# Cached keys and values of the decoder trunk issued from GpSimd's queue instead of SyncE's

**Profile.** One profiled execution on the slowest core, in us unless ns is written; L12 is line 12 of the kernel. 1 busy time (PEld: TensorE's weight loads), 2 busy tenths in 40 slices (PEclk: granted clock), 3 DMA queues, 4 the chain that ended last, 5 costly groups with the idle time before them and its releaser, 6 DMA issues.

```text
span 1680.6 us, 24103 instructions
## 1 busy us (share of the span) xinstructions
PE 1577.4 (94%) x9946; PEld 776.7 (46%) x9946; DVE 504.7 (30%) x1213; ACT 352.0 (21%) x709; POOL 33.6 (2%) x54
## 2 busy tenths in 40 slices
PE   5999898999999999999899998989999999999986
PEld 3676554564333333333257665556433333333322
DVE  2353666650001001010144537765300100100113
ACT  2121254331110111011032114533310111011101
POOL 2000100010000000000000000001000000000000
PEclk9999999899999999999999999999999999999999
DMA  9984699998999999999997658996699999999993
GB/s 389 417 330 153 231 344 377 340 398 335 419 420 419 420 419 420 419 420 420 420 382 284 241 182 289 384 376 264 284 420 420 420 420 420 419 420 420 420 420 160
DMA packets 116263, 611.53 MB, mean 364 GB/s; under 512 B 13362, under 2 KB 15539, under 8 KB 53299
## 3 DMA queue, kind: packets, MB, share of 16 engines
q1 hardware_dynamic: 113442, 597.87, 88.9%
q0 software_dynamic: 2704, 12.03, 1.8%
HBM read 604.04 MB, written 5.81 MB: 363 GB/s over the span
## 4 chain that ended last, share of the span: by engine, by line
PE 75%; DMA 11%; DVE 6%; SPq 3%; ACT 2%; issue 1%; DVEq 0%; POOL 0%; ACTq 0%
PE PS L1258 35%; PE PS L751 10%; DMA big<-in_w_gate 3%; PE PS L1190 3%; DMA ring<-in_w_down 3%; DMA ring<-in_pool_kv 3%; PE PS L1182 3%; PE PS L653 3%; SPq L546 3%; PE PS L1198 3%; PE PS L698 2%; PE PS L1118 2%; PE PS L1222 2%; DVE big L1760 2%; DMA ring<-in_w_ada 2%
## 5 line engine op out<-in xcount | busy, mean ns | idle before, releaser
L1258 PE MATMUL PS<-ring,big 128*64 128x512 f32 x2304 | 510.7, 595 | 16.3 <-DMA ring<-in_w_down 6.9
L1258 PEld LDWEIGHTS PS<-ring,big 128*64 128x64 f32 x2304 | 162.5, 137 | 334.4 <-issue 333.9
L1405 ACT ACTIVATE big<-PS 128x1024 f32<-128x1024 f32 (+5 forms) x226 | 133.2, 612 | 751.5 <-PE PS L1258 325.8
L751 PE MATMUL PS<-mT,ring 128*128 128x320 f32 x768 | 218.2, 436 | 0.0
L1258 PE MATMUL PS<-cst,big 128*64 128x512 f32 x384 | 170.2, 594 | 6.0 <-DMA big<-in_w_gate 3.2
L1760 DVE TENSOR_TENSOR big<-big,PS 128x512 f32<-128x512 f32 (+4 forms) x60 | 38.0, 633 | 456.1 <-PE PS L1258 355.3
L1258 PE MATMUL PS<-big 128*64 128x512 f32 x384 | 170.1, 595 | 0.0
L751 PEld LDWEIGHTS PS<-mT,ring 128*128 128x128 f32 x768 | 142.8, 191 | 57.3 <-issue 2.4
L1258 PEld LDWEIGHTS PS<-cst,big 128*64 128x64 f32 x384 | 50.6, 136 | 74.1 <-issue 70.5
L2306 DVE COPY big<-PS 128x512 f32<-128x512 f32 x16 | 11.1, 692 | 211.7 <-PE PS L1198 211.7
L698 PE MATMUL PS<-ring,cT 128*32 128x128 f32 x1536 | 52.5, 295 | 18.6 <-DMA ring<-in_w_ada 15.9
(11 more groups left out here) (309 smaller groups left out, 1394.4 us busy)
## 6 DMA issues: line engine op xcount, KB each, us to landing
ring<-in_w_up SPq DMA_DIRECT2D x128, 1024.0 KB, 22.3
ring<-in_w_down SPq DMA_DIRECT2D x92, 1024.0 KB, 26.1
ring<-in_pool_kv SPq DMA_DIRECT2D x256, 256.0 KB, 7.4
ring<-in_w_gate SPq DMA_DIRECT2D x64, 1024.0 KB, 22.9
ring<-in_w_ada SPq DMA_DIRECT2D x48, 1024.0 KB, 14.6
cst<-in_w_gate SPq DMA_DIRECT2D x32, 1024.0 KB, 19.8
big<-in_w_gate SPq DMA_DIRECT2D x32, 1024.0 KB, 22.0
ring<-in_w_in SPq DMA_DIRECT2D x24, 1024.0 KB, 5.3
```

The source lines that it names most:

```text
L751: i = mm(PS[:, c % 2, 0:T], in_block(j)[:, k, m * 128:(m + 1) * 128], mT[:, k, :], start=(k == 0), stop=(k == 7))
L1258: i = mm(PS[SLOTS * x:SLOTS * x + SLOTS, out_bank + half, :], stationary(k, x), w, start=(k == 0), stop=(k == steps - 1))
L1405: return nc.scalar.activation(out, in_, ACT.Copy)
```

**Old kernel.**

| what | value |
|---|---|
| median of three runs | 1678.35 us |
| profiled execution, its own time | 1682.37 us |
| its span | 1680.6 us |
| TensorE busy | 1577.4 us (94%) |
| VectorE, ScalarE, GpSimd busy | 504.7, 352.0, 33.6 us |
| SyncE's queue | 597.87 MB, 88.9% of 16 engines |
| GpSimd's queue (software) | 12.03 MB, 1.8% |
| mean rate over the span | 364 GB/s |

**Computes.**

```python
# mixer A: dilated window attention over the cached keys and values (2048 rows per sequence)
k_all = jnp.concatenate([win_k, ak], axis=1)
v_all = jnp.concatenate([win_v, av], axis=1)
branches = [dilated_gather_attn(aq, k_all, v_all, win_k.shape[1], dil, win // dil) for win, dil in A_PATTERNS]
o_a = merge_by_denominator(branches)
# mixer C: stick-breaking attention over paged keys and values (16 pages of 128 rows per sequence)
k_past = cache_sb_k[l][page_table].reshape(db, past_len, C_HEADS, HEAD_DIM)
o_c = stick_breaking(cq, concat(k_past, ck), concat(v_past, cv), past_len, p['b_sb'])
# all mixers, then the output projection
mixed = jnp.concatenate([o_a, o_b, o_c, o_d], axis=-1) @ p['w_out']
```

**Patch.** Keys, values and the last side block are issued by GpSimd, between its own stores, with the same waits as before (the wait for `pre_T` is the one that stands there already); pages, weights and the other side blocks stay with SyncE.

```diff
-                  ("w_in", 6), ("pages", 2), ("window", 0), ("w_in", 7), ("w_in", 8), ("w_in", 9), ("window", 1), ("w_in", 10), ("w_in", 11)]
+                  ("w_in", 6), ("pages", 2), ("w_in", 7), ("w_in", 8), ("w_in", 9), ("w_in", 10), ("w_in", 11)]
...
                 load_pages(l, 2, numbers, 0)
-                load_keys(l, 2)
                 load_side(l, 0)
                 for b in range(2, DB):
-                    load_values(l, b)
-                    if b + 1 < DB:
-                        load_keys(l, b + 1)
                     load_side(l, b - 1)
                     load_pages(l, b, numbers, 1)
                     if b + 1 < DB:
                         numbers = page_numbers(b + 1)
                         load_pages(l, b + 1, numbers, 0)
-                sp.wait_ge(sem["a_rows_mm"], DB * l + DB - 1)
-                sp.dma_start(last_side, w_side[l, DB - 1]).then_inc(window_full[0], 16)
...
                 dma(cv_o[l], tail, sem["scans_landed"])
+                load_keys(l, 0)
+                load_values(l, 0)
                 pool.wait_ge(sem["mixer_final"], 2 * l + 1)
                 dma(ssm_o[l, :, 0, :], D.stp[:, 3, :], sem["scans_landed"])
                 dma(ssm_o[l, :, 1:9, :], D.st0, sem["scans_landed"])
+                load_keys(l, 1)
+                load_values(l, 1)
...
+            def load_keys(l, b):
+
+                if b == 1:
+                    pool.wait_ge(sem["gla_scores_masked"], l + 1)
+                    pool.wait_ge(sem["scans_landed"], l * SCANS + SCANS)
+                elif b > 1:
+                    pool.wait_ge(sem["a_scores_mm"], 8 * l + b - 1)
+                dma(seq.window[b % 2][:, 0:2560], windows[l, b, :, 0:2560], keys_full[b % 2])
+
+            def load_values(l, b):
+
+                if b > 1:
+                    pool.wait_ge(sem["a_rows_mm"], 8 * l + b - 1)
+                for r, at, src in (...):
+                    dma(seq.window[b % 2][r, at], windows[l, b, r, src], window_full[b % 2])
...
                 tokens_out(l, vC, sv_p, sv_s, outputs)
+                for b in range(2, DB):
+                    load_values(l, b)
+                    if b + 1 < DB:
+                        load_keys(l, b + 1)
+                pool.wait_ge(sem["a_rows_mm"], DB * l + DB - 1)
+                dma(last_side, w_side[l, DB - 1], window_full[0])
                 pool.wait_ge(outputs, OUTS * (l + 1))
...
                 window_tokens(l)
+                load_keys(l, 2)
                 page_tokens(l)
```

More of the change, by code:

```diff
@@ L566, in load_pair @@
                         sp.dma_start(ring3(slot, 4)[:, 3:4], w_down[l, NE - 2 + x][:, 3:4]).then_inc(sem["side_full"], 16)
[L568 to L585, removed]
             def load_side(l, c):
@@ L607, in _ @@
                         load("w_ada", l, j, w_ada[l, j])
-                    elif kind == "window":
-                        load_keys(l, j)
-                        load_values(l, j)
                     else:
@@ L2488, in stage_a @@
                 dma(gla_o[l, :, 1:9, :], G.st0, sem["states_landed"])
+            def load_keys(l, b):
[8 more added lines that the diff above has]
+                    pool.wait_ge(sem["a_rows_mm"], 8 * l + b - 1)
+                for r, at, src in ((slice(0, 128), slice(2560, 4864), slice(2560, 4864)), (slice(0, 64), slice(4864, 5120), slice(4864, 5120)),
+                                   (slice(64, 128), slice(5120, 5376), slice(4864, 5120))):
+                    dma(seq.window[b % 2][r, at], windows[l, b, r, src], window_full[b % 2])
             def tokens_out(l, buf, p, s, landed):
```

**Effect.** New time over old: 1.0058, so slower.

| | median | range |
|---|---|---|
| before (6 runs) | 1678.64 us | 1677.44 to 1683.11 us |
| after (6 runs) | 1686.24 us | 1683.15 to 1696.55 us |
| ratio | 1.0058 | 95% interval 1.0040 to 1.0076 |

The change makes the kernel slower by 0.58%, some 8 to 10 us; the interval lies clear of 1. The profiled execution has a span of 1688.0 us where the one of before had 1680.6 us: 7.4 us more. TensorE was busy 1575.0 us (1577.4 before), so its idle time grew from 103.2 to 113.0 us, by 9.8 us.

The account below looks back on a forecast made before the run. The prediction took DMA transfers to set the pace where the eight sequences are attended to. It summed 1678.35 + 3.5 (lost order) - 1 (less idle time of the engines) = 1680.9 us, range 1667 to 1694 us.

Parts of the forecast that it names:

- The transfers set the pace of the sequence steps, and no byte goes away: Where the eight sequences are attended to: DMA engines full at 372 to 391 GB/s, 7.08 MB or 18.8 us per sequence.
- Taking four issues per step from SyncE brings nothing: Between two bursts of pages: SyncE loses 1.78 us and 0.59 us of issues, not the limit, counted as 0.
- The projections ahead don't gain: Projections ahead of the sequences: no idle time of TensorE there is put down to weights; no term in the sum.
- What is lost is order: Sequence steps: GpSimd issues windows sooner, sharing the engines with pages TensorE needs first; +3.5 us in two layers.
- only the eighth sequence's values can get ahead of pages that TensorE still waits for: End of each layer's sequences: last awaited pages are the seventh's; only the eighth's values, 1.31 MB or 3.5 us, can pass.
- Half of a transfer gets ahead: Eighth sequence's values: half of their 3.5 us gets ahead of awaited pages, in two layers, +3.5 us.
- the 1 us to be given back where windows no longer queue behind pages: Sequence steps: a little less idle time of the DMA engines, an estimated gain of 1 us.
- The most that could be won, 25.1 us,: TensorE's idle time on pages, both layers: 25.1 us at most, only if two queues together carry more than one did.
- The slower way, 1692 us by a whole window of 7 us pushed ahead in each layer: Sequence steps: large window rows push pages back by a whole window, 2.62 MB or 7 us, in each layer: 1692 us.

**Why the prediction was right or wrong.**

The main cause first. In a queue of their own, the keys and values of a sequence (its window) no longer stand behind the pages that TensorE needs first. They are issued as soon as their buffer is free, and while both queues had work the windows took some 85% of the bytes. The pages come late, and TensorE's idle time on them rises from 11.7 to 20.6 us. With GpSimd told to hold the windows back until those pages have landed, the idle time is 10.9 us and the kernel's ratio to before 1.0003 (interval 0.9990 to 1.0017), where the change had 1.0058. That the order is the cause is shown by this; how much of the loss comes from the size of the windows' packets is not. Packets of 4,096 bytes in place of 9,216 and 10,240 brought the windows' share down to some 70%, yet that kernel took 1697.8 us, a ratio of 1.0109, with costs of its own in transfer time and in GpSimd.

The prediction was 1680.9 us with a range of 1667 to 1694 us. The measured 1686.24 us lies inside, but it is a clear loss of 0.58%, while the likeliest time stood for almost no change. The range held a gain of 0.7% as well as a loss of 0.9%, so it is little to have met it; the chance of a loss of over 0.3%, 0.37, was the largest of the three, but barely. Point by point:

- **The transfers set the pace of the sequence steps, and no byte goes away.** Right for the rate, 381 to 389 GB/s after and 372 to 391 GB/s before in the same stretches, and for later steps, of some 18.5 us each. It is not so for the first ones: before the change, sequence 3 of layer 1, counted from 0, followed 16 us on the one before, TensorE had no wait for pages, and its pages had landed 2.3 us before they were needed. With the change they landed some 9 us later.
- **Taking four issues per step from SyncE brings nothing.** Right as far as can be measured: with the order kept by a wait, where SyncE no longer issues them either, the ratio to before is 1.0003.
- **The projections ahead don't gain.** Right: with only the first two windows of each layer in GpSimd's queue, the ratio was 0.9995 (0.9980 to 1.0009).
- **What is lost is order.** Right in kind, and shown. The term was mis-sized: +3.5 us was reckoned, and TensorE's waits on pages alone grew by 8.9 us.
- **The step that failed: only the eighth sequence's values can get ahead of pages that TensorE still waits for.** It looked at the end of the stage. But windows pass pages early on as well: sequence 3 of 0 to 7, which had not waited in either layer, waited 4.96 us in layer 0 and 7.00 us in layer 1. The engines being full throughout doesn't repair this: in layer 1, sequence 3 started 7.3 us late and sequence 7 still 7.4 us.
- **Half of a transfer gets ahead.** Wrong as well. The half was given no reason; the packets went about one for one, and the windows took about 0.35 of 0.41 MB in a microsecond.
- **Two smaller terms.** One was left out: TensorE restarted at the lower clock after such a wait, and the sixteen matmuls behind the 7.00 us took 3.64 us, not 1.92 us. The other, the 1 us to be given back where windows no longer queue behind pages, did not show. With the order kept the ratio was 1.0003, and its interval of some 2 us either way is too wide to settle a term of 1 us.
- **The most that could be won, 25.1 us,** was read from a row that adds the idle time of weight loads to that of matmuls. The matmuls alone had 11.7 us, so the ceiling was less than half of what was written.
- **The slower way, 1692 us by a whole window of 7 us pushed ahead in each layer,** was close in layer 1: one wait was 7.00 us, and from sequence 0 to 7 the layer took 124.0 us instead of 116.8 us. The waits didn't simply add up, as sequences 4 and 5 then didn't wait at all, where they had waited 0.39 and 3.22 us. Layer 0 lost less, an estimated 2 to 4 us: it took 121.6 us, against 119.6 us with the windows held back and 117.3 us with the windows of the third to the eighth sequence put back into SyncE's queue.

**What to carry to other kernels.**

When the DMA engines are full, as they were here, the order of issue in one queue is an order of urgency, and moving some loads to a second queue gives that order up. Ask for each moved load what it will pass, at every step and not only the last, and also where nothing waits yet: a step without a wait may live on loads that run ahead; if the queues must be split, let the less urgent one wait until the urgent transfer has landed. Before counting on a share for the urgent queue, compare the sizes of the packets, since the queue with the larger ones took the larger part of the bytes here. Smaller packets are no cure by themselves: the kernel that had them was the slowest.

**What the runs showed of the hardware.**

- While both queues had work, they moved 30 and 33 packets in a microsecond, which was 0.06 MB of pages (2,048 bytes a packet) and 0.34 MB of windows (9,216 and 10,240 bytes). With window packets of 4,096 bytes it was 57 and 68 packets, 0.12 and 0.28 MB.
- A load in five blocks of 2,048 bytes for each row made packets of 4,096 bytes, and the 54.50 MB of GpSimd's queue took 14,128 packets instead of 8,496. From 240 to 300 us, in layer 0, the rate was 371 GB/s and not 384 GB/s; the queue's packets took 9.0% of 16 engines' span and not 8.4%.
- The clock was lower around waits on pages: from 240 to 255 us, with a wait of 4.96 us in it, the granted clock was 0.77, so TensorE ran part of it at 1.2 and not at 2.4 GHz.
- A half of the pages can be late by a small remainder: 112 of 128 increments had come by 1067.52 us, the last at 1076.60 us, while a window was being loaded from the other queue. With the windows held back, the same 16 increments of the second half took at most 1.9 us for sequences 2 to 7 of either layer.
